# Inverting the unit triangular matrices of the gated-delta heads by two levels a step instead of one

## What was changed

Two levels are done in one step: with N the masked product of T and A (both levels' blocks below the diagonal), (1 - N + N^2 - N^3)T replaces two level updates; Z is N transposed. A step has five "hops", one slot after the other: Z = mask(A'U); T -= Z'T; Q = Z'T; T += Z'Q; U = transpose of T. Hops 0, 1 and 3 are taken out of PSUM by VectorE, hops 2 and 4 by ScalarE. Three steps (levels 1-2, 3-4, 5-6) start at slots 18, 24 and 30. The decay mask, the q-k product and the last two taps of the third convolution move to VectorE's part behind hop 1 of the first step; the third silu and the reciprocal square root stand behind hop 4. The head's tail begins a slot earlier. In the last head VectorE's tail is cut into more parts, and the twelve late products of the output projection run eight (tiles 0 and 1) before the mixer's remainder and four after. The level loops that go are in the listing above; the diff keeps the lines that come.

```diff
-LEVELS = 7
-SAMPLE_LEVELS = 4
+MASKS = ((0,), (1, 2), (3, 4), (5, 6), (3,))
+STEPS = 3
...
-G_OWN = 32
-G_READ = 22
+G_OWN = 33
+G_READ = 23
...
-LEVEL_AT = (0, 18, 21, 24, 28, 31, 34)
-LEVELS_DONE = 37
-C_BM = C_LV + LEVELS * P
+HOPS = 5
+HOP_AT = (18, 24, 30)
+LEVELS_DONE = 36
...
-    for n in range(LEVELS):
-        s = 1 << n
-        below = (row // (2 * s) == col // (2 * s)) & (row // s % 2 == 1) & (col // s % 2 == 0)
-        c[:, C_LV + n * P:C_LV + (n + 1) * P] = below if n == 0 else below.T
+    for m, levels in enumerate(MASKS):
+        for n in levels:
+            s = 1 << n
+            below = (row // (2 * s) == col // (2 * s)) & (row // s % 2 == 1) & (col // s % 2 == 0)
+            c[:, C_LV + m * P:C_LV + (m + 1) * P] += below if m == 0 else below.T
...
+                Q = B
...
+                def hop_tiles(step, hop):
+
+                    return (1, 2) if step == 0 or step == 1 and hop in (0, 1, 4) else (1,)
...
+                def hop_product(out, hop, t):
+
+                    if hop == 0:
+                        return nc.tensor.matmul(out, A[:, t, :], U[:, t, :], start=True, stop=True)
+                    if hop == HOPS - 1:
+                        return nc.tensor.transpose(out, T[:, t, :], ident)
+                    return nc.tensor.matmul(out, Z[:, t, :], (Q if hop == 3 else T)[:, t, :], start=True, stop=True)
...
+                    L("g_cv", 2, 3), L("g_tap", 3, 3)
                     for t in range(TT):
                         last = nc.tensor.transpose(tl(b5, t), tl(gqT, t), ident)
                     last.then_inc(sem("g_tok_ps"), 1)
...
+                    for t in range(TT):
+                        last = nc.tensor.matmul(tl(b3, t), tl(gkT, t), tl(gqT, t), start=True, stop=True)
+                    last.then_inc(sem("g_qk_ps"), 1)
+                    for step in range(STEPS):
+                        for hop in range(HOPS):
+                            yield HOP_AT[step] + hop
+                            if step == 0 and hop == 1:
+                                L("g_ss", 2, 2)
+                            bk_a, bk_b = ((b4, b6), (b5, b7))[(HOPS * step + hop) % 2]
+                            L("g_La", HOPS * step + hop + 1, HOPS * STEPS + 1)
+                            hop_product(tl(bk_a, 0), hop, 0).then_inc(sem("g_La_ps"), 1)
+                            L("g_Lb", HOPS * step + hop + 1, HOPS * STEPS + 1)
+                            for t in hop_tiles(step, hop):
+                                last = hop_product(tl(bk_b, t), hop, t)
+                            last.then_inc(sem("g_Lb_ps"), 1)
+                            if step == 1 and hop == 1:
+                                L("g_cv", 3, 3)
+                                for t in range(TT):
+                                    last = nc.tensor.transpose(tl(b3, t), tl(cv[:, 2, :], t), ident)
+                                last.then_inc(sem("g_tok_ps"), 1)
+                            if step == 2 and hop == 1:
+                                W("g_nv")
+                                pe.wait_ge(sem("g_kqm"), 2 * (h + 1))
+                                pe.wait_ge(sem("g_S_in"), 16 * (h + 1))
+                                for m in range(2):
+                                    for a, j, c in pairs():
+                                        last = nc.tensor.matmul(
+                                            b3[c, m * P:(m + 1) * P], kqm[:, m, a * P + 32 * j:a * P + 32 * j + 32],
+                                            S[:, 2 * j + a, :], start=(a == 0), stop=(a == 1))
+                                last.then_inc(sem("g_ks_ps"), 1)
...
+                    squares(1, b5, R)
+                    for step in range(STEPS):
+                        for hop, to in ((2, Q), (HOPS - 1, U)):
+                            n, ts = HOPS * step + hop, hop_tiles(step, hop)
+                            yield HOP_AT[step] + hop
+                            bk_a, bk_b = ((b4, b6), (b5, b7))[n % 2]
+                            L("g_La_ps", n + 1, HOPS * STEPS)
+                            nc.scalar.activation(to[:, 0, :], tl(bk_a, 0), ACT.Copy).then_inc(sem("g_La"), 1)
+                            L("g_Lb_ps", n + 1, HOPS * STEPS)
+                            nc.scalar.activation(to[:, 1:1 + len(ts), :], tiles(bk_b[:, P:P + len(ts) * P], len(ts)),
+                                                 ACT.Copy).then_inc(sem("g_Lb"), 1)
+                            if step == 0 and hop == 2:
+                                yield HOP_AT[step] + 3
+                                W("g_qkdT")
+                                tanh(2)
...
+                    for step in range(STEPS):
+                        for hop in (0, 1, 3, 4):
+                            n, ts = HOPS * step + hop, hop_tiles(step, hop)
+                            yield HOP_AT[step] + hop
+                            bk_a, bk_b = ((b4, b6), (b5, b7))[n % 2]
+                            both = slice(1, 1 + len(ts))
+                            out_b = tiles(bk_b[:, P:P + len(ts) * P], len(ts))
+                            if hop < HOPS - 1:
+                                L("g_La_ps", n + 1, HOPS * STEPS)
+                            if hop == 0:
+                                V.tensor_tensor(Z[:, 0, :], tl(bk_a, 0), lv[step + 1], ALU.mult).then_inc(sem("g_La"), 1)
+                                L("g_Lb_ps", n + 1, HOPS * STEPS)
+                                if step == 1:
+                                    V.tensor_tensor(Z[:, 2, :], tl(bk_b, 2), lv[STEPS + 1], ALU.mult)
+                                    V.tensor_tensor(Z[:, 1, :], tl(bk_b, 1), lv[step + 1], ALU.mult)\
+                                        .then_inc(sem("g_Lb"), 1)
+                                else:
+                                    V.tensor_tensor(Z[:, both, :], out_b, lv[step + 1].unsqueeze(1).broadcast_to(
+                                        [P, len(ts), P]), ALU.mult).then_inc(sem("g_Lb"), 1)
+                            elif hop < HOPS - 1:
+                                sign = ALU.subtract if hop == 1 else ALU.add
+                                V.tensor_tensor(T[:, 0, :], T[:, 0, :], tl(bk_a, 0), sign).then_inc(sem("g_La"), 1)
+                                L("g_Lb_ps", n + 1, HOPS * STEPS)
+                                V.tensor_tensor(T[:, both, :], T[:, both, :], out_b, sign).then_inc(sem("g_Lb"), 1)
+                            if step == 0 and hop == 1:
+                                W("g_decT"), W("g_qk_ps")
+                                for to, m in ((slice(0, 2), C_LP), (slice(2, 3), C_LS)):
+                                    x = decT[:, to, :]
+                                    ins = V.tensor_tensor(x, x, cn[:, m:m + P].unsqueeze(1).broadcast_to(
+                                        [P, to.stop - to.start, P]), ALU.mult)
+                                after(ins)
+                                V.tensor_tensor(qkdT[:], tiles(b3[:, 0:TOK]), decT[:], ALU.mult).then_inc(sem("g_qkdT"), 1)
+                                conv(2, range(1, TAP - 1))
+                            if step == 0 and hop == 4:
+                                silu(2)
+                                rsqrt(nrs[:], nss[:, 1, :], npol[:], after)
+                                after(V.tensor_tensor(nrs[:].unsqueeze(2), nrs[:].unsqueeze(2),
+                                                      bhalf[:, :, bass.ds(h, 1)], ALU.mult))
+                            if step == 1 and hop == 4:
+                                L("g_tok_ps", 3, 3)
+                                for t in range(TT):
+                                    ins = V.tensor_scalar(nv[:, t, :], tl(b3, t), nrs[:, t:t + 1], None, ALU.mult)
+                                ins.then_inc(sem("g_nv"), 1)
+                                L("g_ss", 2, 2)
+                                after(V.tensor_scalar(floor[:], nss[:, 0, :], 1e-6 * HD, 4e-12 * HD, ALU.mult, ALU.add))
+                            if step == 2 and hop == 3:
+                                W("g_ks_ps")
+                                V.scalar_tensor_tensor(out=R[:, 2, :], in0=tl(b3, 0), scalar=gkr[:, 1, 2:3],
+                                                       in1=nv[:, 2, :], op0=ALU.mult, op1=ALU.add)
+                                V.tensor_scalar(oq[:, 2, :], tl(b3, 1), col(eG, 2), None, ALU.mult)\
+                                    .then_inc(sem("g_oq2"), 1)
...
+                    def prompt_state():
+                        W("g_S2_ps"), W("g_S1")
+                        V.scalar_tensor_tensor(out=S1[:], in0=S1[:], scalar=eL[:, 1, bass.ds(h, 1)], in1=b4[:, 0:P],
+                                               op0=ALU.mult, op1=ALU.add).then_inc(sem("g_S1_new"), 1)
...
+                    if last_head(h):
+                        prompt_state()
+                        yield LEVELS_DONE + 8
...
+                    if last_head(h):
+                        yield LEVELS_DONE + 11
```

(71 more changed lines are left out.)

## The program it belongs to

```python
a = jnp.where(strict, jnp.einsum('nbhid,nbhjd->nbhij', kb, kc) * decay, 0.0)
ia = a + jnp.eye(lc, dtype=jnp.float32)
u = lax.linalg.triangular_solve(ia, vc * bc[..., None], left_side=True, lower=True, unit_diagonal=True)
w = lax.linalg.triangular_solve(ia, kb * jnp.exp(gcum)[..., None], left_side=True, lower=True, unit_diagonal=True)
```

## Baseline

| what | value |
|---|---|
| time, median of 3 runs (lowest to highest) | 1936.79 us (1935.11 to 1939.84) |
| the profiled execution: time, span | 1937.03 us, 1935.5 us |
| TensorE matmul busy | 1905.2 us (98%) |
| VectorE busy | 1048.3 us (54%), 5 to 7 tenths in the slices of the gated-delta heads |
| ScalarE busy | 748.8 us (39%) |
| chain of waits that ended last | TensorE 97%, VectorE 2% |
| granted TensorE clock | 0.996 |

### Its profile

One profiled execution on the slowest core, in us unless ns is written; L12 is line 12 of the kernel. 1 busy time (PEld: TensorE's weight loads), 2 busy tenths in 40 slices (PEclk: granted clock), 3 DMA queues, 4 the chain that ended last, 5 costly groups with the idle time before them and its releaser, 6 DMA issues.

```text
span 1935.5 us, 31678 instructions
## 1 busy us (share of the span) xinstructions
PE 1905.2 (98%) x9888; PEld 1618.6 (84%) x9888; DVE 1048.3 (54%) x2318; ACT 748.8 (39%) x1538; POOL 147.8 (8%) x252
## 2 busy tenths in 40 slices
PE   6999999999999999999999999999999999999997
PEld 6999998888888888888888888888888888888886
DVE  6555556777777775574444444433334444444455
ACT  4444445554454543353333333333333333333330
POOL 1111111111111110001111110000000000000000
PEclk9999999999999999999999999999999999999999
DMA  7555564333334335344444444343344444444541
GB/s 217 155 143 149 143 163 115 99 105 104 99 102 110 110 107 163 101 127 125 139 133 127 135 130 125 125 130 128 129 131 121 133 122 128 126 126 157 180 134 66
DMA packets 241444, 249.99 MB, mean 129 GB/s; under 512 B 26488, under 2 KB 159616, under 8 KB 240736
## 3 DMA queue, kind: packets, MB, share of 16 engines
q1 hardware_dynamic: 234192, 233.60, 42.3%
q0 software_dynamic: 7184, 15.52, 2.8%
HBM read 237.67 MB, written 11.35 MB: 129 GB/s over the span
## 4 chain that ended last, share of the span: by engine, by line
PE 97%; DVE 2%; ACT 0%; DMA 0%; issue 0%; DVEq 0%; SPq 0%; POOL 0%; ACTq 0%; POOLq 0%
PE bank L292 70%; PE bank L1928 8%; PE bank L1675 7%; PE bank L1790 2%; PE bank L1196 1%; PE bank L1178 1%; PE bank L1842 1%; PE bank L1172 1%; PE bank L1190 1%; PE bank L405 0%; PE bank L1209 0%; DVE stats L358 0%; PE bank L1136 0%; PE bank L1182 0%; DMA x_res<-in_x_prompt 0%
## 5 line engine op out<-in xcount | busy, mean ns | idle before, releaser
L268 DVE TENSOR_TENSOR w_lo<-raw,w_hi 128x512 fp32r<-128x512 f32 (+2 forms) x828 | 563.4, 688 | 629.3 <-ACT w_hi L263 622.3
L263 ACT ACTIVATE w_hi<-raw 128x512 fp32r<-128x512 f32 (+2 forms) x828 | 499.9, 615 | 741.8 <-PE bank L292 606.8
L292 PE MATMUL bank<-w_hi,aT_hi 128*128 128x512 f32 (+2 forms) x1776 | 700.8, 395 | 3.0 <-DVE aT_lo L420 1.6
L292 PE MATMUL bank<-w_hi,aT_lo 128*128 128x512 f32 (+2 forms) x1776 | 675.0, 380 | 0.0
L292 PE MATMUL bank<-w_lo,aT_hi 128*128 128x512 f32 (+2 forms) x1776 | 673.5, 379 | 0.0
L292 PEld LDWEIGHTS bank<-w_hi,aT_hi 128*128 128x128 f32 x1776 | 335.3, 189 | 58.7 <-issue 8.8
L292 PEld LDWEIGHTS bank<-w_hi,aT_lo 128*128 128x128 f32 x1776 | 334.4, 188 | 55.8
L292 PEld LDWEIGHTS bank<-w_lo,aT_hi 128*128 128x128 f32 x1776 | 335.6, 189 | 46.7
L292 PE MATMUL bank<-w_hi,hT_hi 128*128 128x512 f32 x288 | 112.5, 391 | 0.0
L292 PE MATMUL bank<-w_hi,hT_lo 128*128 128x512 f32 x288 | 112.2, 390 | 0.0
L292 PE MATMUL bank<-w_lo,hT_hi 128*128 128x512 f32 x288 | 112.2, 389 | 0.0
(11 more groups left out here) (353 smaller groups left out, 2031.7 us busy)
## 6 DMA issues: line engine op xcount, KB each, us to landing
raw<-in_ffn_w_gate SPq DMA_DIRECT2D x176, 256.0 KB, 2.7
raw<-in_ffn_w_up SPq DMA_DIRECT2D x176, 256.0 KB, 2.7
raw<-in_ffn_w_down SPq DMA_DIRECT2D x176, 256.0 KB, 3.2
raw<-in_w_in SPq DMA_DIRECT2D x128, 192.0 KB, 2.4
raw<-in_w_in SPq DMA_DIRECT2D x128, 128.0 KB, 2.2
raw<-in_w_in SPq DMA_DIRECT2D x256, 64.0 KB, 2.2
raw<-in_w_out SPq DMA_DIRECT2D x61, 256.0 KB, 3.2
work_b<-in_cache_fox_k POOLq DMA_DIRECT2D x8, 512.0 KB, 4.7
```

What stands on the lines that cost most here:

```text
L263: nc.scalar.activation(w_hi[:, g % RING, 0:width], raw[:, g % RAW, 0:width], ACT.Copy).then_inc(sem("w_high"), 1)
L268: nc.vector.tensor_tensor(w_lo[:, g % RING, 0:width], raw[:, g % RAW, 0:width], w_hi[:, g % RING, 0:width], ALU.subtract).then_inc(sem("w_ ...
L292: last = nc.tensor.matmul(acc[t][:, 0:width], l[:, k0 + n, t * P:(t + 1) * P], r[:, g % RING, 0:width], start=(n == 0 and j == 0), stop=(n ...
```

## On the chip

Slower: a run takes 0.71% more time than it did.

The changed kernel takes 1950.37 us (median of five, 1950.03 to 1951.38) against 1936.79 us before (1935.11 to 1939.84): ratio 1.0071, 95% interval 1.006 to 1.0082. It is 13.6 us slower, above the range that was forecast (1930 to 1948 us).

A forecast was written before the change was run, and what follows sets the result against it. TensorE was taken as the bound: waits +1.3 less records 0.46, about +0.85 us a head, +6.8 us in eight; last head −2, overestimated stalls −1.5; sum +3.3 us, giving 1940 us, range 1930 to 1948.

The forecast's parts named there:

- Fewer records, 0.46 us a head: TensorE, levels 1 to 6: three steps need 68 records a head, not 72, at about 0.115 us each; saves 3.7 us in eight heads.
- About 0.8 us at hop 4 of the first step: TensorE, due at hop 4 at 4.1 us, waits for VectorE's evacuation of hop 3 until about 5.0 us: about 0.8 us.
- About 0.5 us at hop 1 of the second step: Behind hop 4 a silu, nine tiny operations and a split make the next step's Z late by about 0.5 us.
- Waits of +1.3 us a head: Sum of the stall at hop 4 and the late Z of the next step, in each head: +1.3 us.
- Stalls perhaps overestimated by a fifth, 1.5 us off: Correction to the whole sum: the forecast stalls may be a fifth too large, so −1.5 us.
- The last head returns 2 us: Last head: finer tail and late products filling the gap return most of two split waits (1.7 us), with some latency: −2 us.
- The strongest way to a slower kernel: Two-tile steps: ScalarE's and VectorE's evacuations also miss the one-slot distance (1.14 us), another 1 us a head, 1948 us.

## Looking back

### Why the prediction missed

The forecast was 1940 us, from two waits of TensorE, 1.3 us a head together, against 0.46 us for fewer records; it missed because it left out three more waits. The main cause of the loss: in each of the eight gated-delta heads TensorE loses 2.5 us at five places, because the new order puts five PSUM evacuations behind other work in the in-order programs of VectorE and ScalarE, and gets 0.46 us back from fewer matmul records. The period of a head went from 50.11 to 52.16 us, 14.3 us in seven periods; the kernel went from 1936.8 to 1950.4 us. Moving parts by slots, without touching the arithmetic, took the time to 1933.9 us (the kernel before beside it: 1935.8), and the period back to 50.13 us. Eight heads at 2.05 us, less the 2 us that the last head's new order returns, are 14.4 us; 13.6 us were measured.

- *Fewer records, 0.46 us a head.* The count is right: 32 records fewer in the launch. No run isolates the price, 0.115 us in the forecast and 0.112 us between the starts of records in a group (0.45 us for four), but the account of a head closes with either to 0.01 us: +2.51 - 0.46 = +2.05 us, where smaller shifts of up to 0.16 us cancel.
- *About 0.8 us at hop 4 of the first step, behind masks, q-k product, two taps and a split.* Right: 0.75 us, and VectorE's timeline is the one forecast (side work from 1.27 us after hop 1 starts, split done at 4.30 us). The reason was not all of it: with one tap (0.75 us of VectorE) moved earlier the kernel took 1946.9 us, 3.5 us less, and hop 4 still lost 0.29 us. VectorE's split then waited 0.22 us for ScalarE's, which stands behind the evacuation of hop 2.
- *About 0.5 us at hop 1 of the second step, behind the reciprocal square root.* Right: 0.46 us; with steps 2 and 3 a slot later it is gone.
- *Waits of +1.3 us a head, from those two alone.* This is the step that failed: the sum put every other place at nothing. Three more waits stand in every head. Hop 3 of steps 2 and 3 falls on slots 27 and 33, the first of a piece, so a split comes right ahead of its evacuation, and that split waits for ScalarE's, which is behind hop 2: 0.28 us each, lost at hop 4. And the tail at slot 36 needs the copy of v0 while VectorE's split waits for ScalarE's split behind hop 4, two decays and a tanh: 0.74 us. Together 1.30 us a head, 10.4 us in eight. With the tail moved back to slot 37 alone the kernel took 1945.1 us, 5.3 us less (8 x 0.74 is 5.9, of which about 1.2 us came back elsewhere). With steps 2 and 3 a slot later as well it took 1943.4 us: the two waits of 0.28 us were gone, but the one for v0 was back. With the tap moved too it was 1940.6 us, and 1933.9 us once the decays and the tanh stood behind ScalarE's split.
- *Stalls perhaps overestimated by a fifth, 1.5 us off.* No row bore it out, and a fifth of the forecast stalls (8 x 1.3 us) would have been 2.1 us. The two waits that were priced came to 1.21 us instead of 1.3, 0.7 us in eight heads; all five together came to nearly twice the forecast, so the correction had the wrong sign.
- *The last head returns 2 us.* Right: that part alone on the kernel before measured 1933.9 against 1935.8 us. The two named waits of TensorE for VectorE's splits, 0.83 and 0.89 us, became one of 0.2 us in the changed kernel.
- *The strongest way to a slower kernel, evacuations that miss the one-slot distance in the two-tile steps, another 1 us a head.* Near in size (three waits, 1.30 us), but that is luck: 0.74 us of it is at the tail, and the reason was another. From hop to hop it is 1.14 us there (the slots at 662.59 and 663.73 us), which is enough for an evacuation where nothing stands ahead; hop 4 of both steps came in time once hop 3 no longer stood behind a split, with the same one-slot distance. What missed was the place of the splits.

The Trainium skill ("TensorE: Matmul & The Clock Gate", section "Architectural detail: the array is 16× 32×32, not 1× 128×128") says that ScalarE's and VectorE's queues are strict FIFO. This case's traces agree: VectorE stood idle for 1.87 us ahead of a split that waited for ScalarE until 663.70 us, and the evacuation of hop 3, whose products had been started from 663.37 us, began only behind that split, at 664.31 us.

What the new inversion itself is worth: nothing that shows. In the best order tried, heads took 50.13 us against 50.11: the 0.30 us that are left at hop 4 of the first step and some 0.1 us elsewhere give back the saved records. The 1.9 us by which that kernel is faster than the one before are those of the last head's order, which alone gave 2.0 us. Whether the remaining 0.30 us can go as well was not tried.

### What to carry to other kernels

When a chain of dependent products is woven into a stream that keeps TensorE full, its count of records is the small term; write down for each evacuation what stands ahead of it on its engine, and follow that too, across engines: a split that needs another engine's split carries that engine's last wait with it. A delay seen at one engine's own work may hide a second one of nearly the same length, so taking away the first pays only the difference. And check what a shift by a slot brings nearer at its other end: it can rebuild the same wait further on.

### What the runs showed of the hardware

A 128 x 128 fp32 product among these matmuls costs two records of 0.112 us and a transpose one, by the distance between starts, though each record is 0.27 us long. A slot of 0.685 us and six such records would be 1.36 us, and the pair takes 1.37 us, so hardly anything is lost in the change between them. A wait of 0.30 us that the profile names stood for 0.75 us of lost time: hop 4 of the first step began at 656.71 us instead of 656.24, 0.47 us late, and the second part of the group waited again. The wait named with 0.47 us at L1214 stood for 0.74 us, and the losses of 0.28 us were not named at all. Name a place by the waits where you can, but take the size from the starts.
